# Low parts of the gates' weights in the scan: from VectorE to GpSimd

## The diff under test

GpSimd makes the low parts of the gates' halves in place of VectorE: six halves ahead of its first inversion, then four in each inversion, after its steps 4, 11, 18 and 25. VectorE made each half in two pieces at fixed places of its slot; these are gone. GpSimd makes a half in one instruction of 128 x 1024 elements and waits for it.

```diff
--- before.py
+++ after.py
@@ -796,6 +796,13 @@
                     pool.memset(t[:, :, :], 0.0).then_inc(zeroed, 1)
                 for t in low:
                     pool.memset(t[:, :, :], 0.0).then_inc(zeroed, 1)
+                def low_half(h):
+                    if h < 2 * NGATE:
+                        pool.wait_ge(hi_ready, h + 1)
+                        pool.tensor_tensor(raw_half(w_lo, h), raw_half(w_raw, h), hi_half(h).bitcast(F32), ALU.subtract).then_inc(lo_ready, 1)
+                        pool.wait_ge(lo_ready, h + 1)
+                for h in range(6):
+                    low_half(h)
                 for it in range(NUNIT // 2):
                     m = blocks[it % 2]
                     step = both_steps[HALF * (it % 2):HALF * (it % 2) + HALF, :]
@@ -813,6 +820,8 @@
                         pool.tensor_tensor(m[:, 0:j, j + 1:HALF], m[:, 0:j, j + 1:HALF], st, ALU.add).then_inc(inv_chain, 1)
                         done += 2
                         pool.wait_ge(inv_chain, done)
+                        if n in (4, 11, 18, 25):
+                            low_half(4 * it + 6 + (4, 11, 18, 25).index(n))
                     pool.engine_nop().then_inc(inverted, 1)
 
             @block.sync
@@ -977,16 +986,6 @@
                 strict = g.order[:, 0:1, :].broadcast_to([P, NQ, CH])
                 within = g.order[:, 1:2, :].broadcast_to([P, NQ, CH])
                 eyes = g.eyes[:, :].unsqueeze(1).broadcast_to([P, NQ, CH])
-                def low_part(h, q):
-                    if h >= 2 * NGATE:
-                        return
-                    if q == 0:
-                        dve.wait_ge(hi_ready, h + 1)
-                    r = slice(q * (KH // 2), (q + 1) * (KH // 2))
-                    ins = dve.tensor_tensor(raw_half(w_lo, h)[:, r, :], raw_half(w_raw, h)[:, r, :], hi_half(h)[:, r, :].bitcast(F32), ALU.subtract)
-                    if q == 1:
-                        ins.then_inc(lo_ready, 1)
-
                 def bonus_terms(b):
                     def par(name):
                         return param(g, name, b // 2)
@@ -1007,22 +1006,12 @@
                         dve.wait_ge(b_stored, 16 * b)
                     dve.tensor_tensor(bonus[:, :], b_in[:, 2, :], gbank[0][:, 0:HS], ALU.mult).then_inc(b_ready, 1)
 
-                for h in range(2):
-                    for q in range(2):
-                        low_part(h, q)
                 for slot in SLOTS:
                     c = slab_in(slot)
-                    low_part(2 * c + 2, 0)
                     for name, which in DVE_SLOT:
                         n = unit_at(slot, which)
                         if name == "decays" and bonus_in(c) is not None:
                             bonus_terms(bonus_in(c))
-                        if name == "qg":
-                            low_part(2 * c + 2, 1)
-                        if name == "operands":
-                            low_part(2 * c + 3, 0)
-                        if name == "state":
-                            low_part(2 * c + 3, 1)
                         if not has_stage(name, n):
                             continue
                         s, st = n % 2, n % NSET
```

## The program it belongs to

```python
z = h_in @ w_in[layer]
z_attn, z_rwkv, z_gate = jnp.split(z, cuts, axis=-1)
gates = jax.nn.sigmoid(z_gate.astype(f32).reshape(b, s, N_BRANCHES, D_MODEL) + b_gate[layer])
...
def step(state, inp):
    r_t, w_t, k_t, v_t, kk_t, a_t = inp
    sa = jnp.einsum('zbhvk,zbhk->zbhv', state, -kk_t)
    state = (state * w_t[..., None, :] + sa[..., :, None] * (kk_t * a_t)[..., None, :]
             + v_t[..., :, None] * k_t[..., None, :])
    y = jnp.einsum('zbhvk,zbhk->zbhv', state, r_t)
    return state, y
```

## Where the time went without the edit

| | |
|---|---|
| median of 3 runs | 3952.27 us (3950.05 to 3955.77) |
| profiled execution | 3961.35 us, span 3959.6 us |
| TensorE (PE) busy | 3582.5 us, 90% |
| VectorE (DVE) busy | 1654.8 us, 42% |
| GpSimd (POOL) busy | 1627.8 us, 41% |
| ScalarE (ACT) busy | 1057.6 us, 27% |
| mean granted clock of TensorE | 0.925 |

### Profiler output for the unedited kernel

One profiled execution on the slowest core, in us unless ns is written; L12 is line 12 of the kernel. 1 busy time (PEld: TensorE's weight loads), 2 busy tenths in 40 slices (PEclk: granted clock), 3 DMA queues, 4 the chain that ended last, 5 costly groups with the idle time before them and its releaser, 6 DMA issues. The chain is left out here.

```text
span 3959.6 us, 45226 instructions
## 1 busy us (share of the span) xinstructions
PE 3582.5 (90%) x16478; PEld 2909.8 (73%) x16478; DVE 1654.8 (42%) x2026; ACT 1057.6 (27%) x1621; POOL 1627.8 (41%) x1347
## 2 busy tenths in 40 slices
PE   5999999886767899999957789999999999999999
PEld 4477788674545788888844668788888888888887
DVE  3066615663346677776614234432033213312321
ACT  4222211112322344444322222222122112212211
POOL 2033444331003766666633444344444344444443
PEclk9599999996558999999978889999999999999999
DMA  4333343331005545554323343332333333333323
GB/s 156 129 104 98 103 130 119 104 109 56 24 24 140 124 117 126 128 126 118 86 84 120 103 122 106 96 100 86 104 96 95 91 100 98 93 94 107 95 83 108
DMA packets 765541, 405.91 MB, mean 103 GB/s; under 512 B 191390, under 2 KB 726106, under 8 KB 764922
## 3 DMA queue, kind: packets, MB, share of 16 engines
q1 hardware_dynamic: 765434, 404.53, 35.5%
HBM read 345.73 MB, written 58.72 MB: 102 GB/s over the span
## 5 line engine op out<-in xcount | busy, mean ns | idle before, releaser
L131 POOL TENSOR_TENSOR w_lo_b<-w_raw_b,w_hi_b 128x2048 fp32r<-128x2048 f32 (+3 forms) x200 | 743.9, 3720 | 1012.4 <-ACT w_hi_b L124 1007.0
L140 PE MATMUL f_bank<-act_rounded,w_lo_b 128*128 128x512 f32 x1664 | 649.9, 391 | 22.7 <-POOL act_rounded L1896 14.9
L141 PE MATMUL f_bank<-act_rounded,w_hi_b 128*128 128x512 f32 x1664 | 648.9, 390 | 0.0
L142 PE MATMUL f_bank<-act_rounded,w_hi_b 128*128 128x512 f32 x1664 | 648.8, 390 | 0.0
L124 ACT CAST w_hi_b<-w_raw_b 128x2048 fp32r<-128x2048 f32 (+3 forms) x200 | 313.0, 1565 | 927.1 <-PE f_bank L142 862.5
L131 POOL TENSOR_TENSOR w_lo<-w_raw,w_hi 128x2048 fp32r<-128x2048 f32 x63 | 290.8, 4617 | 587.8 <-ACT w_hi L124 587.8
L140 PE MATMUL bank<-h_hi,w_lo 128*128 128x512 f32 x1008 | 405.5, 402 | 20.1 <-POOL w_lo L131 13.5
L141 PE MATMUL bank<-h_lo,w_hi 128*128 128x512 f32 x1008 | 396.2, 393 | 0.0
L142 PE MATMUL bank<-h_hi,w_hi 128*128 128x512 f32 x1008 | 396.2, 393 | 0.0
L140 PEld LDWEIGHTS f_bank<-act_rounded,w_lo_b 128*128 128x128 f32 x1664 | 313.4, 188 | 89.4 <-POOL act_rounded L1896 15.3
L141 PEld LDWEIGHTS f_bank<-act_rounded,w_hi_b 128*128 128x128 f32 x1664 | 313.5, 188 | 65.1
(11 more groups left out here) (319 smaller groups left out, 5373.7 us busy)
## 6 DMA issues: line engine op xcount, KB each, us to landing
w_raw<-in_w_in_dram SPq DMA_DIRECT2D x63, 1024.0 KB, 5.4
w_raw_b<-in_w_ffn_gate_dram SPq DMA_DIRECT2D x44, 1024.0 KB, 5.2
w_raw_b<-in_w_ffn_up_dram SPq DMA_DIRECT2D x44, 1024.0 KB, 5.1
w_raw_b<-in_w_ffn_down_dram SPq DMA_DIRECT2D x64, 704.0 KB, 4.4
gate_w_plain<-in_w_in_dram SPq DMA_DIRECT2D x64, 512.0 KB, 4.5
w_raw_b<-in_w_out_dram SPq DMA_DIRECT2D x16, 1024.0 KB, 5.7
zt<-out SPq DMA_DIRECT2D x60, 256.0 KB, 2.6
zt<-lout SPq DMA_DIRECT2D x40, 256.0 KB, 2.0
```

The source lines that it names most:

```text
L131: pool.tensor_tensor(g.w_lo[n.slot][:, 0:k, :], g.w_raw[n.slot][:, 0:k, :], g.w_hi[n.slot][:, 0:k, :].bitcast(F32), ALU.subtract).then_inc ...
L140: pe.matmul(bank, wl, hi[:, ka, :], start=start and j == 0, stop=False)
L141: pe.matmul(bank, wh, lo[:, ka, :], start=False, stop=False)
L142: ins = pe.matmul(bank, wh, hi[:, ka, :], start=False, stop=stop and j == len(ks) - 1)
```

## A guess before measuring

In the scan TensorE was taken as the limit, idling most at the state output (37.7 us in 15 waits). Terms -16 + 9 + 1 - 1 = -7 us gave 3945 us, 8 times in 10 between 3928 and 3966.

## On the chip

Run time went up by 0.67%.

The changed kernel takes 3978.77 us (median of 7 runs), the kernel before 3950.05 us beside it: ratio 1.0067, 95% interval 1.0043 to 1.0092 (the ratio is estimated from all runs and is not exactly the quotient of the medians). It is slower by about 27 us, 17 to 36 by this interval. VectorE's busy time fell by 31 us and GpSimd's rose by 123 us; TensorE's did not change.

What follows compares the result with a forecast made beforehand.

Steps and rivals of the forecast that it cites:

- What the change takes off the path: Before qg at the state output: one VectorE piece of low parts per pair of slots removed, 15 x 1.07 = 16 us.
- That the halves fit into GpSimd's idle time: GpSimd's inversions: four halves of about 2.3 us, 9.2 us together, just fit the 10.2 us idle before each inversion.
- The way to slower that it named: GpSimd half holds VectorE in each such slot's bonus terms or decays: qg 1 us later, 3975 us; slower given 0.24.
- The start of the scan: First inversion has no idle room: TensorE's 8.7 us wait grows by up to 9.2 us; very first half about 1 us more.
- The other 1 us: Start of the scan: the very first half costs about 1 us more on GpSimd than on VectorE.
- Inversions without VectorE's low parts beside them: GpSimd's inversions that no longer meet L986 may give back 2 or 3 us, an estimate only; 1 us entered the sum.

## Looking back

### Why the prediction was wrong

The forecast was 3945 us, a gain of 7 us; the kernel took 3978.8 us, about 27 us (0.67%) more than before. The main cause: GpSimd's instruction of 2.4 us, one for each half slab of low parts, holds VectorE's operations with two SBUF inputs until it ends, and the places chosen put it on stages that TensorE waits for. In the trace of the changed kernel all 29 such operations that began within a half ended 0.27 to 0.54 us after it. With one of the four halves of each inversion moved from step 4 to step 9, and nothing else changed, the kernel took 1.0000 times the time before (interval 0.9981 to 1.0020) instead of 1.0067 (1.0043 to 1.0092).

- **What the change takes off the path: right.** The forecast held that one piece of VectorE's low parts a pair of slots, 1.07 us in front of qg (a factor in TensorE's state output), lies on TensorE's path, 16 us in all. Moving that piece to the head of the slot, with no work on GpSimd, made the kernel 0.55% faster (0.9945, interval 0.9921 to 0.9968): 21 to 22 us, with an interval of 13 to 31 that holds the 16. In the traces the steady part of the scan (from its fifth slot to its 31st) became 18 us shorter, and the wait at the state output fell from 3.1 to 2.1 us a slot with bonus terms.
- **That the halves fit into GpSimd's idle time: true, and the wrong question. This step failed.** The forecast compared 9.2 us of new work with 10.2 us of idle time an inversion, and so put the cost of the halves in the steady part at nothing. GpSimd did keep idle time. But a half that began 0.13 us ahead of an operation of VectorE's operands (the matrices that it prepares for TensorE) stretched it from 0.58 to 2.57 us. In the slots without bonus terms the operands ended at 19.9 us instead of 18.7 on average. SyncE issues its next loads only then, and the rows of the bonus terms behind them, so that the bonus terms began at 7.3 us of the next slot instead of 6.3. That is about as much as the removed piece gave. With the halves the steady part took 649 us in the trace, and with the piece moved and no halves 629: the term put at nothing was 19 us there. The forecast looked at VectorE's chain from the bonus terms on and never asked what starts it.
- **The way to slower that it named: it happened in part, beside the one that it did not see.** The forecast gave 3975 us if a half falls on the bonus terms or on the decays (the operations between them and qg) of each such slot. In the profiled execution a half held a decay in 3 of 12 slots; TensorE then waited 5.0 to 6.2 us at the state output, in the other nine 3.0 us on average (3.1 before, 2.1 with the piece moved and no halves). Against the kernel with the piece moved, qg ended 1.7 us later, of which 1.2 us are the late start of the bonus terms and 0.5 us a longer way from there to qg. How the loss divides over many executions is not settled: when the first half was made ahead of the inversion, the operands were free again, halves fell on the decays in 5 slots, and by the ratio half of the loss stayed (1.0032, interval 1.0010 to 1.0053).
- **What the clock adds.** Of what the move from step 4 to step 9 gave in the traces, about half lies behind the state output: the same work took 11.5 us up to the next slot instead of 12.3, and the granted clock was 1.00 (2.4 GHz) there in 10 of 12 slots instead of 5. Multiplied by the mean granted clock both come to 11.2 us. What decides whether the clock falls was not found: in the changed kernel it stayed at 1.00 behind a wait of 3.30 us and was 0.76 for 7.2 us behind one of 2.98 us.
- **The start of the scan: the size about right, the reason wrong.** The forecast put 10 us there, 9.2 of them on an 8.7 us wait that it took for one of the first inversion. That wait comes near the end of the scan (2026.69 us) and did not change. The other 1 us, for the first half made later, came true (a wait of 16.8 us instead of 15.8). What the start did cost was 12.4 us up to the fifth slot. In it TensorE waits three times 1.9 to 2.7 us and once 0.5 us for halves that GpSimd makes at fixed steps of its first inversion, and 2.3 us for the inverses; the fourth slot alone grew from 18.0 to 26.1 us. Waits for VectorE's first operands fell in turn, so that all its waits there are 7.0 us longer; the rest is TensorE's longer busy time (86.4 us for 81.0), which was not taken apart. With halves 0 to 9 back on VectorE the start was as short as before and the kernel 0.48% below the changed one.
- **Inversions without VectorE's low parts beside them.** The forecast guessed that 2 or 3 us come back and put only 1 into its sum. The inversions became 7 to 8 us longer for four halves of 2.4 us, so some 2 us of GpSimd's time did come back in each.
- **The sum.** By the medians and ratios, with the piece removed worth 21 us and the start costing 12, the held operations must cost some 36 us to come to a loss of 27; the loss and the removed piece each have an interval of about 10 us on each side. The traces show 19 us. The difference stays open. Putting the start back on VectorE and the first half at step 9 brought 0.9973 (0.9946 to 1.0000), in the direction of the 0.9945 of the removed piece, but the interval doesn't say how much is still missing.

### What to carry to other kernels

Idle time on GpSimd is free only where VectorE's operations with two SBUF inputs at that moment are not on the path: lay a long GpSimd instruction over VectorE's timeline, not only over GpSimd's own. Whether shorter GpSimd instructions for the same work would hold VectorE less was not run. Before counting a removed piece as gain, follow the chain back to what starts it, here VectorE's operands of the slot before, over SyncE's order of loads. A wait in a table of totals has a time in the timeline; look it up before a term is built on it.

### What was not expected of the hardware

- One half of 128 x 1024 elements held one operation of VectorE with two SBUF inputs for its whole length (0.58 to 2.57 us), while two with an input in PSUM ran inside a half at their usual 0.86 and 0.42 us. A copy with a single SBUF input was held as well, 2.47 us instead of about 0.6.
- The mean granted clock of TensorE was 0.67 for 7.2 us behind a wait of 6.13 us, and 0.76 behind one of 2.98 us, but 1.00 behind one of 3.30 us, all in one trace: a wait can cost more than its length, and its length alone does not tell.
